# Attention scores read from PSUM 1,024 columns at a time, with the eight PSUM banks shared out anew

## The edit

The two score buffers become two banks each and VectorE takes scores by up to 1,024 columns in one instruction, once both 512-column products are there. Three banks are left for turned blocks and one for group results. With one result buffer, a group's first product waits until the group before has been moved out, and ScalarE's move stands at the beginning of its step instead of the end. VectorE's order of takes and low parts in a step is rearranged.

```diff
-    SB, TB = 2, 4
+    SB, TB = 2, 3
+    WB = 2 * PB
+    WIDE = 2 * BANK
+    n_wide = [(s % QT) // WB + 1 for s in range(STEPS)]
+    first_wide = [sum(n_wide[:s]) for s in range(STEPS)]
+    CW = sum(n_wide)
...
+    def wide_width(s, j):
+        return min(WIDE, (s % QT + 1) * P - j * WIDE)
...
-        sps = [a.ps(f"sps{i}", [P, BANK]) for i in range(SB)]
+        mask = a.sb("mask", [P, WIDE])
+        sps = [a.ps(f"sps{i}", [P, 2, BANK]) for i in range(SB)]
         tps = [a.ps(f"tps{i}", [P, PB, P]) for i in range(TB)]
-        ops = [a.ps(f"ops{i}", [P, 2, GW]) for i in range(2)]
+        ops = a.ps("ops", [P, 2, GW])
...
-                c = first[s] + j
-                w = width(s, j)
-                out = sps[c % SB][:, 0:w]
-                wait(pe, scores_out, it * CH + c - SB + 1)
+                w, k = width(s, j), it * CW + first_wide[s] + j // 2
+                out = sps[k % SB][:, j % 2, 0:w]
+                if j % 2 == 0:
+                    wait(pe, scores_out, k - SB + 1)
...
+                if j % 2 or j + 1 == n_chunks[s]:
+                    mm.then_inc(scored, 1)
...
-                    wait(pe, moved, 2 * (it * GROUPS + g - 1))
-                    if g % HG == 0:
-                        wait(pe, rden_out, (it * GROUPS + g) // HG)
+                    wait(pe, moved, 2 * (it * GROUPS + g))
+                    if g % HG == HG - 1:
+                        wait(pe, rden_out, (it * GROUPS + g) // HG + 1)
...
+                if (s - TURN_LAG) % 2 == 0:
+                    at(TURN_LAG + 3, lambda t, n: move(t, n // 2))
                 at(TURN_LAG, lambda t, n: [high(t, n, j) for j in range(n_chunks[n])])
                 at(1, exps)
-                if (s - TURN_LAG) % 2 == 0:
-                    at(TURN_LAG + 3, lambda t, n: move(t, n // 2))
...
-                c, w = first[s] + j, width(s, j)
-                wait(dve, scored, it * CH + c + 1)
+                k, w = it * CW + first_wide[s] + j, wide_width(s, j)
+                dve.wait_ge(scored, k + 1)
                 if j:
-                    wait(dve, scores_out, it * CH + c)
+                    wait(dve, scores_out, k)
...
-                for k, (second, j) in enumerate(alternate(scores_now, turns, 1)):
+                takes = [(min(2 * j + 1, scores_now - 1), 0, j) for j in range(n_wide[s] if scores_now else 0)]
+                for k, (_, second, j) in enumerate(sorted(takes + [(j + 1, 1, j) for j in range(turns)])):
```

More of the change, by code:

```diff
@@ L486, in attend @@
     ALL = GROUPS * PAIRS
-    assert CH % SB == 0 and CH % TB == 0 and GROUPS % 4 == 0
+    assert CW % SB == 0 and GROUPS % 4 == 0
     def chunks_before(it, s):
         return it * CH + first[s] if s >= 0 else it * CH - CH + first[s + STEPS]
+    def wide_width(s, j):
+        return min(WIDE, (s % QT + 1) * P - j * WIDE)
     def width(s, j):
@@ L533, in attend @@
         yl = a.sb("yl", [HEAD_DIM, 2, GW], F32R)
-        least = a.sb("least", [P, ROWS, PB])
+        least = a.sb("least", [P, ROWS, 2])
         den = a.sb("den", [P, 2, 2 * HG])
@@ L538, in attend @@
         ident = a.sb("ident", [P, P])
-        mask = a.sb("mask", [P, BANK])
-        sps = [a.ps(f"sps{i}", [P, BANK]) for i in range(SB)]
+        mask = a.sb("mask", [P, WIDE])
+        sps = [a.ps(f"sps{i}", [P, 2, BANK]) for i in range(SB)]
         tps = [a.ps(f"tps{i}", [P, PB, P]) for i in range(TB)]
-        ops = [a.ps(f"ops{i}", [P, 2, GW]) for i in range(2)]
+        ops = a.ps("ops", [P, 2, GW])
         inverse_sums = nc.dram_tensor("inverse_sums", (2, HG * GW), F32, kind="Internal").ap()
@@ L605, in load_head @@
                 one = bass.ds(h, 1) if not isinstance(h, int) else slice(h, h + 1)
-                wait(sp, scored, chunks_before(it, QT * (hp + 1)) - CH if hp == 0 else it * CH)
+                wait(sp, scored, (it - 1) * CW + first_wide[QT] if hp == 0 else it * CW)
                 wait(sp, weighed, it * GROUPS - GT if hp == 0 else it * GROUPS)
@@ L675, in gpsimd @@
                                     pattern=[[-1, P]], channel_multiplier=1).then_inc(const_ready, 1)
-            nc.gpsimd.affine_select(out=mask[:, BANK - P:], in_=mask[:, BANK - P:], compare_op=ALU.is_ge, fill=MASKED,
+            nc.gpsimd.affine_select(out=mask[:, WIDE - P:], in_=mask[:, WIDE - P:], compare_op=ALU.is_ge, fill=MASKED,
                                     base=0, pattern=[[-1, P]], channel_multiplier=1).then_inc(const_ready, 1)
@@ L722, in score @@
                 nc.tensor.matmul(out, q1[hp][:, i * P:(i + 1) * P], k1[hp][:, keys], start=True, stop=False)
-                nc.tensor.matmul(out, q2[hp][0:K, i * P:(i + 1) * P], k2[hp][0:K, keys], start=False, stop=True)\
-                    .then_inc(scored, 1)
+                mm = nc.tensor.matmul(out, q2[hp][0:K, i * P:(i + 1) * P], k2[hp][0:K, keys], start=False, stop=True)
+                if j % 2 or j + 1 == n_chunks[s]:
+                    mm.then_inc(scored, 1)
             def turn(it, s, j):
@@ L733, in turn @@
                     t0 = (j * PB + k) * P
-                    mm = nc.tensor.transpose(tps[c % TB][:, k, :], probs[s % ROWS][:, t0:t0 + P], ident[:, :])
+                    mm = nc.tensor.transpose(tps[(it * CH + c) % TB][:, k, :], probs[s % ROWS][:, t0:t0 + P], ident[:, :])
                 mm.then_inc(turned, 1)
@@ L753, in weigh @@
                     for t in (ph, pl):
-                        mm = nc.tensor.matmul(ops[b][:, 0, c0:GW], val[hp][:, kt, :], t[b][:, kt, c0:GW],
+                        mm = nc.tensor.matmul(ops[:, 0, c0:GW], val[hp][:, kt, :], t[b][:, kt, c0:GW],
                                               start=(kt == 0 and t is ph), stop=(kt == KT - 1 and t is pl))
@@ L760, in weigh @@
                         wait(pe, rden_ready, f + 1)
-                        nc.tensor.transpose(ops[b][0:2 * HG, 1, 0:P], rden[:, f % 2, :], ident[:, :]).then_inc(rden_turned, 1)
+                        nc.tensor.transpose(ops[0:2 * HG, 1, 0:P], rden[:, f % 2, :], ident[:, :]).then_inc(rden_turned, 1)
             def step(it, s, begun):
@@ L803, in exps @@
                 w = (i + 1) * P
-                wait(act, scores_out, it * CH + first[s] + n_chunks[s])
+                wait(act, scores_out, it * CW + first_wide[s] + n_wide[s])
                 f = (it * GROUPS + g) // HG
@@ L807, in exps @@
                 nc.scalar.activation(probs[s % ROWS][:, 0:w], probs[s % ROWS][:, 0:w], ACT.Exp,
-                                     bias=least[:, s % ROWS, n_chunks[s] - 1:n_chunks[s]], scale=-1.0,
+                                     bias=least[:, s % ROWS, n_wide[s] - 1:n_wide[s]], scale=-1.0,
                                      accum_out=den[:, f % 2, s % (2 * HG):s % (2 * HG) + 1]).then_inc(probs_ready, 1)
@@ L817, in high @@
                 nc.scalar.activation(ph[g % 2][:, j * PB:j * PB + n, i % 2 * P:(i % 2 + 1) * P],
-                                     tps[c % TB][:, 0:n, :], ACT.Copy).then_inc(high_out, 1)
+                                     tps[(it * CH + c) % TB][:, 0:n, :], ACT.Copy).then_inc(high_out, 1)
             def move(it, g):
@@ L826, in move @@
                     wait(act, rden_stored, 16 * (f - 1))
-                    nc.scalar.activation(rden_rows[:, f % 2, :], ops[b][0:2 * HG, 1, 0:P], ACT.Copy).then_inc(rden_out, 1)
+                    nc.scalar.activation(rden_rows[:, f % 2, :], ops[0:2 * HG, 1, 0:P], ACT.Copy).then_inc(rden_out, 1)
                 wait(act, summed, n - 1)
                 wait(act, gated, 2 * (n - AR + 1))
-                nc.scalar.activation(att[:, n % AR, :], ops[b][0:HEAD_DIM, 0, :], ACT.Copy).then_inc(moved, 1)
-                nc.scalar.activation(low_sum[:, b, :], ops[b][HEAD_DIM:P, 0, :], ACT.Copy).then_inc(moved, 1)
+                nc.scalar.activation(att[:, n % AR, :], ops[0:HEAD_DIM, 0, :], ACT.Copy).then_inc(moved, 1)
+                nc.scalar.activation(low_sum[:, b, :], ops[HEAD_DIM:P, 0, :], ACT.Copy).then_inc(moved, 1)
             def step(it, s, begun):
@@ L867, in take @@
                     wait(dve, turned, chunks_before(it, s - ROWS + 1))
-                c, w = first[s] + j, width(s, j)
-                wait(dve, scored, it * CH + c + 1)
+                k, w = it * CW + first_wide[s] + j, wide_width(s, j)
+                dve.wait_ge(scored, k + 1)
                 if j:
-                    wait(dve, scores_out, it * CH + c)
-                out, scores, found = probs[s % ROWS][:, j * BANK:j * BANK + w], sps[c % SB][:, 0:w], least[:, s % ROWS, j:j + 1]
+                    wait(dve, scores_out, k)
+                scores = sps[k % SB][:, :, :].rearrange("p a b -> p (a b)")[:, 0:w]
+                out, found = probs[s % ROWS][:, j * WIDE:j * WIDE + w], least[:, s % ROWS, j:j + 1]
                 before = least[:, s % ROWS, j - 1:j] if j else None
-                if j + 1 == n_chunks[s]:
-                    nc.vector.tensor_tensor_reduce(out, scores, mask[:, BANK - w:], 1.0, before if j else 3 * MASKED,
+                if j + 1 == n_wide[s]:
```

(9 more changed lines are left out.)

## What the kernel has to compute

```python
for blk in range(S // Q_BLOCK):              # Q_BLOCK = 128, S = 2048
    q0 = blk * Q_BLOCK
    q1 = q0 + Q_BLOCK
    s = jnp.einsum("bhqd,bhkd->bhqk", q[:, :, q0:q1], k[:, :, :q1]).astype(jnp.float32)
    s = s + cum[:, :, q0:q1, None] - cum[:, :, None, :q1]
    causal = (q0 + jnp.arange(Q_BLOCK))[:, None] >= jnp.arange(q1)[None, :]
    p = jax.nn.softmax(jnp.where(causal, s, -jnp.inf), axis=-1)
    outs.append(jnp.einsum("bhqk,bhkd->bhqd", p.astype(v.dtype), v[:, :, :q1]))
```

## Baseline

| | |
|---|---|
| median of 3 runs | 2448.28 us (2444.05 to 2450.11) |
| the profiled execution: its own time | 2449.44 us |
| its span | 2447.6 us |
| granted TensorE clock, mean | 0.991 |
| busy over the span | PE 97%, PEld 84%, DVE 56%, ACT 46%, POOL 25% |
| inside the attention, 1200 to 1300 us | PE 98.18, PEld 87.98, DVE 87.12, ACT 83.60 us of 100, clock 1.00 |

### Profiler output for the unedited kernel

How to read it: one execution, slowest core, us unless ns; L and a number is a source line. 1 busy time by engine, 2 the same in 40 slices (tenths; PEclk the granted TensorE clock), 3 DMA queues, 4 the chain that set the end, 5 groups by cost and what they waited for, 6 DMA issues and landing times. The chain is left out here.

```text
span 2447.6 us, 36536 instructions
## 1 busy us (share of the span) xinstructions
PE 2381.9 (97%) x13441; PEld 2050.0 (84%) x13441; DVE 1358.7 (56%) x2768; ACT 1120.2 (46%) x2036; POOL 613.7 (25%) x719
## 2 busy tenths in 40 slices
PE   8999999999997999999999999989999999999998
PEld 7888889999886888888888888877888888887787
DVE  3332122121004888888888888845544576667633
ACT  2131111011113888888888888831013555657300
POOL 0000000000000355555455555525430000000343
PEclk9999999999998999999999999999999999999999
DMA  6425344332215554456644456357533443447672
GB/s 198 137 77 140 112 121 121 112 115 104 69 63 129 115 124 116 110 119 140 139 116 111 115 125 138 105 174 235 164 130 98 146 153 120 139 138 242 224 256 83
DMA packets 221258, 328.78 MB, mean 134 GB/s; under 512 B 17420, under 2 KB 144716, under 8 KB 215260
## 3 DMA queue, kind: packets, MB, share of 16 engines
q1 hardware_dynamic: 220568, 325.91, 47.1%
q0 software_dynamic: 512, 0.53, 0.1%
HBM read 199.89 MB, written 126.48 MB: 133 GB/s over the span
## 5 line engine op out<-in xcount | busy, mean ns | idle before, releaser
L886 DVE TENSOR_TENSOR at_pl<-at_tps,at_ph 128x512 fp32r<-128x512 f32 (+3 forms) x640 | 370.8, 604 | 16.0 <-ACT at_ph L817 16.0
L817 ACT ACTIVATE at_ph<-at_tps 128x512 fp32r<-128x512 f32 (+3 forms) x640 | 318.5, 537 | 130.1 <-PE at_tps L734 122.6
L323 ACT ACTIVATE pa_stg<-pa_ps 128x512 fp32r<-128x512 f32 (+1 forms) x128 | 76.5, 598 | 637.5 <-PE pa_ps L250 637.5
L734 PE MATMUL at_tps<-at_ident,at_probs 128*128 128x128 f32 x2176 | 341.0, 274 | 7.2 <-DVE at_pl L886 7.2
L754 PE MATMUL at_ops<-at_ph,at_val 128*128 128x256 f32 (+1 forms) x1152 | 315.7, 296 | 0.3 <-DVE at_pl L886 0.2
L807 ACT ACTIVATE at_probs<-at_probs,at_least 128x128 f32<-128x128 f32 (+15 forms) x256 | 308.1, 1204 | 9.1 <-DVE at_least L875 8.9
L250 PE MATMUL pa_ps<-pa_xh,pa_wh 128*128 128x512 f32 x768 | 301.0, 392 | 3.4 <-DVE pa_wl L376 3.4
L722 PE MATMUL at_sps<-at_k,at_q 128*128 128x512 f32 (+3 forms) x640 | 279.2, 436 | 24.6 <-DMA at_k<-forget_sums 15.0
L250 PE MATMUL pa_ps<-pa_xl,pa_wh 128*128 128x512 f32 x768 | 300.0, 391 | 0.0
L250 PE MATMUL pa_ps<-pa_xh,pa_wl 128*128 128x512 f32 x768 | 299.9, 390 | 0.0
L754 PE MATMUL at_ops<-at_pl,at_val 128*128 128x256 f32 (+1 forms) x1152 | 295.2, 282 | 0.0
(11 more groups left out here) (186 smaller groups left out, 4548.9 us busy)
## 6 DMA issues: line engine op xcount, KB each, us to landing
at_q<-q_halves SPq DMA_DIRECT2D x45, 512.0 KB
at_k<-k_halves SPq DMA_DIRECT2D x45, 512.0 KB
q_halves<-pa_stg SPq DMA_DIRECT2D x32, 512.0 KB, 3.9
k_halves<-pa_stg SPq DMA_DIRECT2D x32, 512.0 KB, 3.7
v_halves<-pa_stg SPq DMA_DIRECT2D x32, 512.0 KB, 2.8
y_gated<-re_work SPq DMA_DIRECT2D x32, 512.0 KB, 3.0
at_val<-v_halves SPq DMA_DIRECT2D x15, 1024.0 KB, 17.3
pa_wst<-in_attn_w_in SPq DMA_DIRECT2D x14, 1024.0 KB, 7.2
```

The costliest lines, as they stand in the source:

```text
L323: nc.scalar.activation(out, source(kind, s), func, scale=scale).then_inc(evac_h, 1)
L734: mm = nc.tensor.transpose(tps[c % TB][:, k, :], probs[s % ROWS][:, t0:t0 + P], ident[:, :])
L817: nc.scalar.activation(ph[g % 2][:, j * PB:j * PB + n, i % 2 * P:(i % 2 + 1) * P], tps[c % TB][:, 0:n, :], ACT.Copy).then_inc(high_out, 1)
L886: nc.vector.tensor_tensor(pl[g % 2][at], tps[c % TB][:, 0:n, :], raw(ph[g % 2][at]), ALU.subtract)\
```

## Measured

Run time went up by 2.8%.

The changed kernel takes 2516.34 us (median of 4 runs, 2513.75 to 2518.99) against 2446.16 us for the kernel before in the same comparison: a ratio of 1.0285, 95% interval 1.0266 to 1.0305, or 70 us slower. The forecast was 2458 us, at most 2490 us.

What follows compares the result with a forecast made beforehand. In the attention TensorE was taken to set the pace, with VectorE close behind. A gain of 35 us against losses of 21, 10 and 14 us, together 45 us, made it 10 us slower: 2458 us, range 2422 to 2490 us.

Steps and rivals of the forecast that it cites:

- the start of a head: First turned blocks of a head: with three buffers and copies ahead of evacuation, 0.9 us more a head, 14 us.
- two thinner rings: One result buffer and three turned-block buffers: 21, 10 and 14 us lost, together 45 us.
- the collision of the move with the longest exponential: Group's first product waits for the move: second step 1.3 us a head, 21 us; fourth step 0.6 us, 10 us.
- the 35 us of gain: Attention: most of 33 us of score waits and part of 15 us of product waits for low parts would go.
- The strongest way to the other side: VectorE's relief ends nearly all 58 us of TensorE's waits; collisions cost only the second step's 21 us: about 2411 us.

## Afterwards

### Why the prediction was wrong: the start of a head was sized rightly, the gain never came

**What the prediction said.** It expected 10 us more: 35 us gained because VectorE would have fewer takes and scores would wait less, and 45 us lost to two thinner rings of PSUM buffers. The kernel became 70 us slower, a ratio of 1.0285 (1.0266 to 1.0305).

**The main cause.** Two banks went from the rings that TensorE really leaned on to the scores. With three turned-block buffers instead of four as the only change, the kernel took 2482.17 us, 35 us more than before. With one result buffer instead of two as the only change it took 2471.33 us, 24 us more. With both, and narrow takes in the four score banks, it took 2497.46 us, 50 us more. The remaining 19 us, to 2516.34 us, come from the wide takes in their new place on VectorE; moving only VectorE's low parts one place forward in the changed kernel brought it down to 2482.89 us.

**Right: the collision of the move with the longest exponential.** The prediction read, from the row of the exponential, the two copies and the product's start, that a group's first product in the second step of a head would wait 1.3 us, and 0.6 us in the fourth step. With one result buffer alone the second step grew by 1.23 us and the fourth by 0.60 us, and no other step by more than 0.1 us. In both steps the product started about 0.1 us behind the end of the move. Those two estimates made 31 us; the run with only that change measured 24 us. The Trainium skill, "Perfetto Trace Analysis", section "Optimizing Tensor Performance", says that independent matmul groups should rotate through different PSUM banks, so that the evacuation of one overlaps the next one's matmuls. The trace agrees: with one bank for results TensorE stood for 1.20 us until the copies of the last group were done.

**Right for the start of a head: turned blocks run out of buffers.** The prediction put 0.9 us a head on the first steps. In the changed kernel the first step grew by 0.50 us, and a wait of 0.52 us for a low part followed the move in the second. But with three buffers as the only change the first two steps grew by 0.44 and 0.94 us, 1.4 us and not 0.9: alone, this loss was larger than forecast. In the changed kernel it falls in the second step together with the collision, and that step grew by 1.75 us and not by 0.94 + 1.23. In all, the first four steps of a head grew by 2.85 us, 46 us over 16 heads, against 45 us forecast; that the two agree so closely is in part luck.

**Wrong: the 35 us of gain.** This is the step that failed. The prediction took the waits of the kernel before as a list of separate losses, and struck off those that the change would end. The gain is 2.2 us a head and belongs to steps 5 to 16, for in the trace before all waits of scores stood in steps 6 to 13; these twelve steps grew by 1.7 us. The 3.9 us between, 62 us over 16 heads, account for the miss of about 60 us. By the terms of the sum: the single result buffer was put at 31 us and measured 24 us alone; the three turned-block buffers were put at 14 us and measured 35 us alone; the two losses together were put at 45 us and measured 50 us beside four narrow score banks; and the 35 us of gain became 19 us of loss. Three things stood behind it.

First, the ring of turned blocks was costed only where it already ran dry, in the first steps. With three buffers alone, step 12 of a head grew by 0.52 us and step 16 by 0.40 us, and from 840 to 1600 us turned blocks waited 61.9 us for low parts where they had waited 9.7 us.

Second, TensorE works in its program's order, and a wait that ended came back at the next tight place. In step 9 of a head, with three turned-block buffers as the only change, a score wait of 0.55 us was gone and turned blocks waited 0.92 us. With both thin rings, and narrow takes in four score banks, the waits of scores, 30.7 us before, were gone altogether, while the waits of turned blocks for low parts were 58.4 us and the kernel was 50 us slower. The two thin rings, each as the only change, cost 35 + 24 = 59 us; beside the four score banks they cost 9 us less, where most of 33 us of score waits was to be gained.

Third, the prediction counted how many takes VectorE would save, and not where each take would stand. From 840 to 1600 us VectorE's own waits for scores rose from 48.8 to 146.1 us, and low parts stood behind them. A timeline of the changed kernel shows it. ScalarE's two high parts, then VectorE, about step 12 of a head (start, length, idle time before and what ended it):

```profile
1245.59 1.08 ACT L826 ACTIVATE at_ph<-at_tps 128x512 fp32r<-128x512 f32 x2
```

```profile
1246.52 1.23 DVE L888 TENSOR_SCALAR_CACHE_REDUCE at_probs<-at_sps 128x1024 f32<-128x1024 f32 x1 [0.18 <-PE at_sps L731]
1247.67 0.08 DVE L888 DVE_READ_ACCUMULATOR at_probs<-at_sps 128x1 f32 x1
1247.67 0.69 DVE L896 TENSOR_TENSOR at_pl<-at_tps,at_ph 128x512 fp32r<-128x512 f32 x1
```

and TensorE's weight loads just behind:

```profile
1247.81 0.19 PEld L763 LDWEIGHTS at_ops<-at_pl,at_val 128*128 128x128 f32 x1
1248.47 0.42 PEld L743 LDWEIGHTS at_tps<-at_ident,at_probs 128*128 128x128 f32 x4 [0.48 <-issue]
```

Two high parts took 1.08 us from 1245.59 us, so the first was done by about 1246.2 us and its low part could have followed. But VectorE stands idle for 0.18 us until the second score product of the wide take is there, then takes for 1.23 us, and only then forms the low part, which ends at 1248.36 us. TensorE waits 0.48 us, and its turned blocks start at 1248.47 us, just after that low part has freed their buffer. With the low parts one place forward, the waits of turned blocks for low parts fell from 53.6 to 23.5 us (840 to 1600 us), VectorE's waits for scores from 146.1 to 32.9 us, and the time by 33 us, while the takes stayed as wide as they were.

**The strongest way to the other side**, a faster kernel of 2411 us, supposed that nearly all of TensorE's waits end. They did not end, for the reasons above.

**What stays open.** No run has the single result buffer without the earlier move, or the earlier move alone. The wide takes could not be tried with four turned buffers and two result buffers, since they need four of the eight banks. By the medians they are worth about 5 us once the low parts come first (2482.89 against 2487.91 us with narrow takes), but the intervals of the two ratios, 1.013 to 1.016 and 1.0152 to 1.0186, overlap. Nor is it known whether the 9 us between 59 and 50 us come from the deeper score ring or from the two losses overlapping.

### What to carry to other kernels

When buffers are moved from one ring to another, work out for every step of the schedule when each ring would run dry, and not only where it runs dry now: an engine that works in order exchanges one wait for the next, so a list of waits is no list of gains (here 30.7 us of score waits ended, and some 9 us of time were gained). Where a consumer engine is made to take larger pieces, look at what stands behind each piece in its program; a short operation that frees a buffer belongs ahead of a long one that must still wait for its input. The Trainium skill, "Perfetto Trace Analysis", section "Optimizing Scalar/DVE Operations", says that grouping helps a saturated engine, and that breaking instructions up may help where an engine that isn't saturated causes bubbles on another; here, with VectorE busy for 75 us of 100, undoing the wide takes gave 19 us, which agrees, and reordering around them gave 33 us; once the low parts came first, the width of a take made no difference that the runs settle.

### What the runs showed of the hardware that was not expected

A take of twice the columns is far from free. Groups of instructions from 840 to 1600 us (busy us and mean ns of one behind the first bar, idle time before behind the second), in the kernel before: the second or third take of a row, which also reads the least value so far (at_least), and the first take of a row.

```profile
L878 DVE TENSOR_SCALAR_CACHE_REDUCE at_probs<-at_sps,at_least 128x512 f32<-128x512 f32 x179 | 133.8, 748 | 13.5 <-DVE at_probs L878 0.5
L878 DVE TENSOR_SCALAR_CACHE_REDUCE at_probs<-at_sps 128x512 f32<-128x512 f32 x175 | 119.3, 682 | 45.1 <-PE at_sps L723 45.1
```

The first take of a row in the changed kernel:

```profile
L888 DVE TENSOR_SCALAR_CACHE_REDUCE at_probs<-at_sps 128x1024 f32<-128x1024 f32 x111 | 135.9, 1225 | 58.8 <-PE at_sps L731 57.1
```

One of 1,024 columns took 1,225 ns where the two of 512 that it replaces took 682 + 748 = 1,430 ns, 205 ns less by the lengths of the records. But records of neighbours overlap: the wide take in the timeline above ends at 1247.75 us, and the low part behind it starts at 1247.67 us. So one take fewer saves less than that. Over the whole kernel, with 256 takes fewer, VectorE's busy time, in which an overlap counts once, fell by 1358.7 - 1324.1 = 34.6 us, 135 ns for each take saved. That is little to buy with two PSUM banks.
